# A network of two mLSTM layers and a neighbourhood-attention block: filler steps paused, the last norm in halves, weight blocks handed over by pieces

**Profile.** The page is one execution under the profiler, slowest core; times in us unless marked ns, Lnnn a source line. Parts: engine busy times, 40 slices in busy tenths (PEclk is TensorE's granted clock), DMA queues, the critical chain, the costliest instruction groups (busy, mean ns, idle before and its releaser), DMA issues.

```text
span 2610.8 us, 31103 instructions
## 1 busy us (share of the span) xinstructions
PE 2414.1 (92%) x12253; PEld 1918.8 (73%) x12253; DVE 1024.6 (39%) x2016; ACT 1019.2 (39%) x1751; POOL 1077.5 (41%) x604
## 2 busy tenths in 40 slices
PE   5999978999999999887999999997999888999997
PEld 2777646977777888764797777786787566888886
DVE  1678843141011179984323111224311682103322
ACT  2335564443223242557444332324322673322323
POOL 1347733423343434773443343343442322444443
PEclk7999988999999999999999999999999999999998
DMA  5644301334445233220133344323122111343321
GB/s 209 201 165 131 111 17 33 113 129 162 161 163 178 96 107 97 80 74 17 34 114 112 113 138 137 113 81 121 49 77 55 49 22 49 98 128 97 97 97 49
DMA packets 166690, 265.89 MB, mean 102 GB/s; under 512 B 28304, under 2 KB 52368, under 8 KB 166544
## 3 DMA queue, kind: packets, MB, share of 16 engines
q1 hardware_dynamic: 158192, 249.54, 29.8%
q10 hardware_dynamic: 8352, 14.35, 1.6%
HBM read 255.46 MB, written 8.39 MB: 101 GB/s over the span
## 4 chain that ended last, share of the span: by engine, by line
PE 76%; DVE 9%; ACT 7%; POOL 3%; issue 3%; DMA 1%; SPq 0%; ACTq 0%; DVEq 0%; POOLq 0%
PE bank L598 22%; PE bank L600 22%; PE bank L599 22%; DVE bank L2013 3%; DVE acc L2043 2%; PE bank L568 2%; POOL w_lo L2398 2%; PE bank L707 1%; POOL conv_acc L2460 1%; PE bank L1022 1%; PE bank L847 1%; PE bank L580 1%; PE bank L1008 1%; DMA w_raw<-in_w_ada 1%; ACT w_hi L1205 1%
## 5 line engine op out<-in xcount | busy, mean ns | idle before, releaser
L2398 POOL TENSOR_TENSOR w_lo<-w_raw,w_hi 128x1024 fp32r<-128x1024 f32 x336 | 796.9, 2394 | 1096.8 <-ACT w_hi L1205 1096.2
L598 PE MATMUL bank<-h_hi,w_lo 128*128 128x512 f32 (+1 forms) x1856 | 726.4, 391 | 49.9 <-POOL w_lo L2398 23.2
L599 PE MATMUL bank<-h_lo,w_hi 128*128 128x512 f32 (+1 forms) x1856 | 702.3, 378 | 0.0
L600 PE MATMUL bank<-h_hi,w_hi 128*128 128x512 f32 (+1 forms) x1856 | 702.2, 378 | 0.0
L1205 ACT ACTIVATE w_hi<-w_raw 128x1024 fp32r<-128x1024 f32 x344 | 341.4, 1040 | 784.6 <-PE bank L600 756.1
L598 PEld LDWEIGHTS bank<-h_hi,w_lo 128*128 128x128 f32 x1856 | 354.3, 191 | 160.2 <-issue 83.1
L600 PEld LDWEIGHTS bank<-h_hi,w_hi 128*128 128x128 f32 x1856 | 354.3, 191 | 65.4
L599 PEld LDWEIGHTS bank<-h_lo,w_hi 128*128 128x128 f32 x1856 | 355.2, 191 | 62.9 <-issue 3.4
L2013 DVE SCALAR_TENSOR_TENSOR bank<-a_pad,params,bank 128x512 f32<-128x512 f32 x406 | 275.9, 751 | 1.9
L598 PE MATMUL bank<-f_hi,w_lo 128*128 128x512 f32 (+1 forms) x576 | 215.2, 374 | 3.5 <-DVE columns L1818 2.4
L600 PE MATMUL bank<-f_hi,w_hi 128*128 128x512 f32 (+1 forms) x576 | 210.8, 366 | 0.0
(11 more groups left out here) (299 smaller groups left out, 3406.0 us busy)
## 6 DMA issues: line engine op xcount, KB each, us to landing
w_raw<-in_w_ff SPq DMA_DIRECT2D x128, 512.0 KB, 4.5
w_raw<-in_w_in SPq DMA_DIRECT2D x112, 512.0 KB, 3.7
w_raw<-in_w_ada SPq DMA_DIRECT2D x96, 512.0 KB, 4.8
w_raw<-in_w_in SPq DMA_DIRECT2D x64, 256.0 KB, 3.2
w_raw<-in_w_out SPq DMA_DIRECT2D x32, 512.0 KB, 3.3
w_raw<-in_w_mod SPq DMA_DIRECT2D x24, 512.0 KB, 5.8
x_spill<-x_all ACTq DMA_DIRECT2D x3, 2048.0 KB, 8.3
x_old<-x_spill ACTq DMA_DIRECT2D x2, 2048.0 KB, 8.9
```

Of the source, the lines that this page charges most:

```text
L598: pe.e.matmul(ps, w_lo[t][:, c0:c0 + P], hi, start=first, stop=False, skip_group_check=True)
L599: pe.e.matmul(ps, w_hi[t][:, c0:c0 + P], lo, start=False, stop=False, skip_group_check=True)
L600: return pe.e.matmul(ps, w_hi[t][:, c0:c0 + P], hi, start=False, stop=last, skip_group_check=True)
L2398: pool.e.tensor_tensor(w_lo[t][:, place], raw[s][:, 0:size], w_hi[t][:, place].bitcast(F32), ALU.subtract).then_inc(raw_free[s], 1)
```

**Old kernel.**

| What | Value |
|---|---|
| Median of 3 runs | 2603.74 us (2602.95 to 2610.06) |
| Profiled execution | 2612.12 us |
| its span | 2610.8 us |
| TensorE busy | 2414.1 us, 92% of the span |
| Vector, Scalar, GpSimd busy | 39%, 39%, 41% |
| Mean granted clock of TensorE | 0.967 |

**Reference program.**

```
for l in range(2):
    mod = silu(c) @ w_ada[l] + b_ada[l]            # six rows: shift, scale, gate
    h = rms_norm(x, g_pre_mix) * (1 + sc) + sh
    u = h @ w_in[l]                                # x_m, z, glu_a, glu_b
    h_m = sigmoid(z) * group_norm(mlstm(q, k, v, gates))          # 4 heads of 256
    a   = silu(group_norm(conv31(glu_a * sigmoid(glu_b))))
    x = x + gt_mix * rms_norm(concat(h_m, a) @ w_out[l], g_post_mix)
    f = square(relu(h2 @ w_ff1[l])) @ w_ff2[l]     # h2: the norm of x, modulated
    x = x + gt_mlp * rms_norm(f, g_post_mlp)
# the second block
z_a, b_gate, c_gate, x_in, q, k, v, z_b, g_a, g_b = split(h @ w_in_2)
attn = neighbourhood_attention(rope(q), rope(k), v, k_ctx, v_ctx, rpb)   # 16 heads of 64
y_a = (silu(z_a) * b_gate * conv3(c_gate * x_in)) @ w_out_conv
y_b = (silu(z_b) * attn) @ w_out_attn
y = (sigmoid(g_a) * y_a + sigmoid(g_b) * y_b) @ w_o
out = x + gt * rms_norm(y, post_g)
```

**Patch.** Five things are changed.

1. Weight blocks by pieces. In `gemm_steps` every block but the last of a group is done in two rounds: k-steps 0 and 1 of the four tiles, then 2 and 3. Each round awaits one piece, and marks that piece as read. `read_by` has an entry for each piece, and Scalar's copy of a piece waits for that entry. The first block of a seam's next group marks its pieces too. In such a block the products for the modulation (`gemv_products`) come after two k-steps of the first tile, where they came after four.
2. `w_out` late. For the first group of `w_out` each bank is taken at its tile's first k-step, and not all four at once; its blocks stay whole.
3. `g_b` in parts. `GATE_PARTS` names the tiles that are done together: in the first group (0, 1), (2), (3), in the second (0), (1), (2, 3). A part runs over the first block for all its tiles, then over the second, and awaits the blocks one at a time. In the second group Scalar and GpSimd turn to the next block (`feed.ahead`) in the middle of the part (2, 3).
4. The pause. `gate_step` puts a filler step into iterations with u % 4 < 3 for u below 10, none into 10 to 13, one into each of 14 to 29, none into 30 and 31: 24 in all, as before.
5. The last norm in halves. The part of `seam` that makes a last group in halves is now `last_group`, and `w_o`'s second group uses it. Vector's residual comes in two halves, with the copies of two output banks behind each; the transposes of the first output bank stand beside the last tile, the second ahead of the second half's sum of squares, the other two behind it. The output tile `y_tok` has another place in memory.

```diff
+GATE_PARTS = (((0, 1), (2, ), (3, )), ((0, ), (1, ), (2, 3)))
+def gate_step(u):
+    return u % 4 < 3 if u < 10 else 14 <= u < 30
...
@@ gemm_steps (TensorE) @@
-                ps = [banks.take(bank(n), drained(n)) for n in tiles]
+                ps = [None if late else banks.take(bank(n), drained(n)) for n in tiles]
...
-                    block_ready(blk)
-                    for m in range(4):
-                        for k in range(4):
-                            yield
...
+                    whole = late or last_kh
+                    for ks in [range(4)] if whole else [range(2), range(2, 4)]:
+                        block_ready(blk, range(2) if whole else [ks[0] // 2])
+                        for m in range(4):
+                            for k in ks:
+                                yield
+                                if ps[m] is None:
+                                    ps[m] = banks.take(bank(tiles[m]), drained(tiles[m]))
...
+                            if m == 3 and not (last_kh and k == 3):
+                                done = block_read, (*blk, k)
+                                mm.then_inc(block_read.mark(*done[1]), 1)
+                            if m == 0 and ks[0] == 0:
+                                gemv_products()
...
+                        for n in (range(2) if whole else [ks[0] // 2]):
+                            read_by[blk, n] = done
...
@@ scalar_program, feed_piece @@
-                        before, which = read_by[split_keys[b - HL]]
+                        before, which = read_by[split_keys[b - HL], n]
...
@@ mixer, TensorE @@
-                                   lambda n: (y_copied, (f"mix{l}", n, 1)))
+                                   lambda n: (y_copied, (f"mix{l}", n, 1)), late=True)
...
@@ tile_steps (TensorE) @@
-                for blk in blocks:
-                    block_ready(blk)
-                for m in range(4):
...
+                for part in GATE_PARTS[group]:
+                    tiles = [4 * group + m for m in part]
+                    ps = [banks.take(bank(n), drained(n)) for n in tiles]
+                    for kh, blk in enumerate(blocks):
+                        block_ready(blk)
+                        for i, m in enumerate(part):
+                            for k in range(4):
...
@@ second (TensorE; the same line on Scalar, GpSimd and the queues) @@
-                    if u % 4 < 3 and u < len(work):
+                    if gate_step(u):
                         next(filler)
...
-                    gemm("w_o", g, DT, lambda k: (h_hi[k][:, :], h_lo[k][:, :], merged.at(k)), lambda n: ("w_o", n),
-                         lambda n: (y2_copied, (n,)))
-                finish_square("second")
+                gemm("w_o", 0, DT, merged_tile, lambda n: ("w_o", n), lambda n: (y2_copied, (n, 1)))
+                last_group(("w_o", DT, merged_tile, lambda n: ("w_o", n), lambda n, s: (y2_copied, (n, s))),
+                           {(0, 1): [(finish_half, "second", 0)], (1, 3): [(out_bank, 0)]})
+                out_bank(1)
+                finish_half("second", 1)
+                out_bank(2)
+                out_bank(3)
...
@@ second (Vector) @@
-                residual("second", y2, lambda n, _: y2_copied.at(n), g_2o, lambda n: x[n])
+                for s in range(2):
+                    residual("second", y2, lambda n, i: y2_copied.at(n, i), g_2o, lambda n: x[n], s)
+                    for j in (2 * s, 2 * s + 1):
+                        dve.wait_ge(*full.at("out", j, 0))
+                        dve.e.tensor_copy(y_tok[:, j, 0:512], banks.of["out", j, 0][:, :]).then_inc(out_dve.mark(j), 1)
```

More of the change, by code:

```diff
@@ L710, in square_half, with half, last_group @@
                     banks.release(bank)
-            def seam(c, last, c2, first, beside=None):
+            def half(ps, blk, m, k, operand, s, start, stop):
+                hi, lo, ready = operand
+                pe.wait_ge(*ready)
+                return three(ps, slot_of[blk], 512 * k + P * m, hi[:, HALF[s]], lo[:, HALF[s]], start, stop)
+            def last_group(last, beside_b):
                 key, kt, rhs, bank, drained = last
                 n_kh = kt // 4
[L718 to L721, removed]
                 def take_pairs(s):
@@ new lines, in tile_steps, with out_bank @@
+                feed.prefetch()
+            def out_bank(j):
+                for half in range(2):
+                    ps = banks.take(("out", j, half), ((out_dve, out_act)[half], (j,)))
+                    for f in range(4):
+                        n = 4 * half + f
+                        pe.wait_ge(*x_new.at("second", n, j // 2))
+                        m = pe.e.transpose(ps[:, f * P:(f + 1) * P], x[n][:, j * P:(j + 1) * P], ident[:, :])
+                    m.then_inc(banks.close(("out", j, half)), 1)
@@ L1179, in tensor_program @@
             second()
-            for j in range(N_CH):
-                for half in range(2):
-                    ps = banks.take(("out", j, half), ((out_dve, out_act)[half], (j,)))
-                    for f in range(4):
-                        n = 4 * half + f
-                        pe.wait_ge(*x_new.at("second", n, 1))
-                        m = pe.e.transpose(ps[:, f * P:(f + 1) * P], x[n][:, j * P:(j + 1) * P], ident[:, :])
-                    m.then_inc(banks.close(("out", j, half)), 1)
         head_scores = {}
@@ L1795, in scalar_program @@
             second()
-            for j in range(N_CH):
-                act.wait_ge(*full.at("out", j, 1))
-                act.wait_ge(*full.at("w_o", DT - 1))
-                act.e.activation(y_tok[:, j, 512:1024], banks.of["out", j, 1][:, :], ACT.Copy).then_inc(
-                    out_act.mark(j), 1)
         def attn_free(n):
@@ L2384, in vector_program @@
             second()
-            for j in range(N_CH):
-                dve.wait_ge(*full.at("out", j, 0))
-                dve.e.tensor_copy(y_tok[:, j, 0:512], banks.of["out", j, 0][:, :]).then_inc(out_dve.mark(j), 1)
         def pool_program():
```

170 lines of the change are left out of this document (97 added, 73 removed).

**Forecast.** TensorE works through nearly the whole span, so a change gains at most the waits it ends, plus clock losses behind them. From 2603.74 us, -9.3 - 6.9 - 1.5 + 3.6 - 4 - 5.9 = -24.0 gives 2579.7, told as 2580; range 2568 to 2592.

**Outcome.** Faster: a run takes 1.2% less time than it did.

The changed kernel takes 2573.41 us (median of 4 runs, 2571.92 to 2579.89) against 2605.09 us of the kernel before in the same comparison (4 runs, 2602.95 to 2610.06): 31.7 us less, a ratio of 0.9881 with a 95% interval of 0.9858 to 0.9903. The forecast was 24.0 less and 2580, the range 2568 to 2592. The profiled execution took 2573.12 us, its span 2571.8. That is 39.0 less than the profiled span of before, which belonged to an execution 7 us above its median, while this one lies at its own.

The account below looks back on a forecast made before the run.

Parts of the forecast that it names:

- z_b and g_b: Starts of z_b and g_b: TensorE's idle time and the half-clock stretch behind it go, -9.3 and -6.9 us.
- The cover of 8 steps: End of g_b: its first block is free with 8 steps, 5.4 us, still to do, covering the split of z_b's first block.
- The attention: Pause of the filler steps around iteration 10: scores of iteration 11 come 3.4 us earlier, fillers move elsewhere; net -1.5 us.
- Rival 1: Attention: the pause gives all it looks like, nothing holds iteration 11's scores; 9.9 us go instead of 1.5, time 2571; chance 0.09.
- One sign of being wrong: Attention: a granted clock below 1.00 in iterations 11 to 30 would show the prediction wrong.
- Rival 4: Attention: clock falls while the filler rests, iterations 10 to 13, and does not recover there; slower, 2622 at 12 iterations; chance 0.05.
- w_out: Head of w_out, both layers: wait moves behind seven steps to the transposes, half clock falls on w_out's own steps; +3.6 us.
- Rival 2: w_out: its waits go altogether, 9.4 us and the clock, because y_t is early; -14 for +3.6, time 2562; chance 0.05.
- Pieces elsewhere: Shorter split waits, mostly in the mixers, 1.5 us; seams 1.2; GpSimd's rotation 1.3; together -4 us, from 0 to -10.
- The rotation: GpSimd's rotation, queued behind two splits, awaited 5.5 us by TensorE: 1.3 us of that wait saved.
- The last norm: End of kernel: halves put 3 us in TensorE's way but shorten the residual and output copies behind; -5.9 us, from -9 to -2.

**Why the prediction was right, and where its sum was off.**

**z_b and g_b** came as reckoned: -9.4 (the -13.9 of the last stage without the 4.5 that the end gives) and -7.1 for -9.3 and -6.9. The cover of 8 steps was the right quantity, and with 4 steps in its place (tiles one at a time) the waits came back at 1.91 and 4.16 us.

**The attention** came to -1.6 for -1.5, and the experiment gives it to the pause. But one step was wrong. I had the scores of iteration 11 wait for L2187 (now L2233). They did not; the transposes behind them did, since banks are taken in turn, and without the filler step the one that L2233 frees falls to the transposes:

```profile
2043.89 1.01 PE L1015 MATMUL bank<-k,q 64*128 64x256 f32 x4
...
2047.31 0.70 PE L1015 MATMUL bank<-k,q 64*128 64x256 f32 x4
...
2048.78 3.20 DVE L2226 TENSOR_SCALAR prob<-prob,misc 128x512 f32<-128x512 f32 x2
...
2051.91 0.68 DVE L2233 COPY q<-bank 128x512 f32<-128x512 f32 x1
2052.64 1.97 PE L1025 MATMUL bank<-ident,prob 128*128 128x128 f32 x8 [4.20 <-DVE q L2233]
```

The scores of iteration 11 start 3.42 us after those of 10, and the stall of 4.20 comes behind them. What holds L2233 up is the one named, Vector's normalisation at 3.20 beside GpSimd's splits. From iteration 9 to 12 TensorE now takes 21.2 us for 24.0, 2.8 less where I had 3.4, and so the size nearly held. Rival 1 had its premise, for nothing holds the scores of iteration 11, but not its gain.

One sign of being wrong that the prediction named did appear: the granted clock fell below 1.00 in iterations 11 and 12, behind this stall.

```profile
2052.60:2056.40 3.80, 3.76 (x24) 3.14 (x24) 3.23 (x14) 2.25 (x9) 1.42 (x2) 0.50 0.39 131
2056.40:2059.00 2.60, 2.60 (x16) 1.83 (x15) 0.54 (x2) 0.72 (x2) 0.00 (x0) 0.65 0.26 51
```

About 2.8 us are lost there. The sum had no clock in this term, although before the change a stretch at 0.67 stood behind the filler's wait of 5.58 as well (2074.6 to 2079.8, 1.7 lost). Rival 4 wanted the clock to stay down while the filler rests, and there it fell: from 2059 to 2149 the clock was 1.00.

**w_out** is the term whose wait moved as forecast and whose size was wrong: +3.6 was forecast, +0.9 is the difference of the stages, and late or early taking makes a difference of 0.1. The wait did move behind the seven steps:

```profile
411.01 0.40 PE L606 MATMUL bank<-a_hi,w_hi 128*128 128x512 f32 x1
413.37 0.30 PE L872 MATMUL bank<-ident,y_t 128*128 128x128 f32 x1 [1.96 <-DVE y_t L1987]
414.78 0.33 PE L872 MATMUL bank<-ident,y_t 128*128 128x128 f32 x1 [1.11 <-DVE y_t L1987]
416.27 0.40 PE L872 MATMUL bank<-ident,y_t 128*128 128x128 f32 x1 [1.17 <-DVE y_t L1987]
416.99 1.33 PE L872 MATMUL bank<-ident,y_t 128*128 128x128 f32 x5 [0.31 <-DVE y_t L1987]
```

```profile
417.20:424.00 6.80, 6.80 (x28) 5.64 (x28) 2.81 (x5) 4.09 (x7) 4.87 (x4) 0.81 0.01 2
```

But it is not one wait of 6 us. Each of the first transposes waits for its own part of y_t, and is done as soon as that is there, so that only the last ones lie behind Vector's end, where before all eight did. w_out's next step starts 1.0 us behind the end of Vector's last y_t, where it starts 1.3 behind it in the kernel before and 1.9 in the run with early banks. The clock still fell behind the waits, to 0.81 over 6.80 us, 1.3 lost where I had 2.3; part of this falls on the transposes. Against the run with early banks the two nearly cancel. The order shown ahead of the prediction has `y_normed` on each of the first four transposes; I had read them as one wait. Rival 2 fell as reckoned: Vector runs through to its last y_t, which ends 10.1 us after its first operation of the stage before the change and 10.2 after it.

**Pieces elsewhere** is the other term that was off. The rotation gave 1.4 for 1.3, but the stage behind it, q, k and v of the second block, lost 2.5, for which the sum had nothing. The first 40 us of that stage, before and after:

```profile
1804.20:1824.20 20.00, 16.66 (x89) 12.75 (x89) 9.21 (x12) 6.67 (x11) 10.30 (x6) 0.98 0.24 72
1824.20:1844.20 20.00, 16.43 (x68) 12.43 (x67) 6.70 (x8) 8.23 (x17) 7.15 (x4) 1.00 0.18 54
```

```profile
1785.30:1805.30 20.00, 16.66 (x85) 12.80 (x85) 9.22 (x12) 5.92 (x10) 10.30 (x6) 0.92 0.29 92
1805.30:1825.30 20.00, 16.75 (x65) 12.52 (x63) 5.89 (x8) 8.30 (x17) 6.28 (x3) 0.91 0.18 53
```

The granted clock fell from 0.98 and 1.00 to 0.92 and 0.91. With whole blocks everywhere the two stages took 15.61 and 187.87, as before the change; with halves in x_m and the seams alone, 14.26 and 191.46. So the loss comes with the pieces at the seam, not with the halves in q, k and v, and the two stages together lost 1.1.

Of the waits in the mixers I had counted 1.5 us, since the blocks awaited are whole ones that Scalar reaches late. That was true of these waits, and the step that failed is to stop there: Scalar was late because Vector's L2043 was, and Vector because of a split that the halves bring forward by one piece. The in-projections gained 2.1 and 5.6. Whole blocks everywhere cost 12 us by the medians, of which the in-projections are 7.6 in the traces.

**The last norm** gave 4.5 to 4.6 for 5.9. Its parts, the timeline of after against the earlier trace rows:

```profile
2556.20 0.28 PE L606 MATMUL bank<-h_hi,w_hi 128*128 128x256 f32 x1
```

```profile
2560.32 0.87 DVE L1935 SCALAR_TENSOR_TENSOR y_second<-y_second,columns,bank 128x256 f32<-128x256 f32 x2 [2.67 <-ACT bank L1277]
...
2565.47 0.75 DVE L1928 TENSOR_TENSOR x_all<-x_all,y_second 128x256 f32<-128x256 f32 x2
...
2568.50 0.60 ACT L1814 ACTIVATE y_tok<-bank 128x512 f32<-128x512 f32 x1 [1.11 <-PE bank L1077]
```

From the residual's start to its end 5.9 us, as taken from the seam, and 5.6 from there to the end of the span, for 5.4. The matmuls, though, ended 4.6 later (2586.36 before, less the offset of 34.5 between the traces where w_o starts, is 2551.9; now about 2556.5), where I had added 3 and said 0 to 4. That is the mis-sized term, 1.6 of it. From there to the end of the span pass 15.3 us, 0.2 less than I took.

**The sum** of -24.0 and the -31.7 of the medians differ by 7.7. The in-projections (some 6) and w_out (2.7 to 3.5), less the tail (1.4), would make that up. But the stages add up to the -39.0 of the profiles, and this reckoning leaves out others: the MLPs and seams gave 6.6 for the 1.2 forecast, 2.6 lie ahead of the first matmul, and q, k and v lost 2.5. How the 7.3 us between profiles and medians are spread over the stages is not known, so that the forecast fell inside its range by terms off in both directions is partly luck.

**What to carry over.**

Giving back a buffer in pieces can pay where nobody waits for that buffer: it moves the work that refills it away from an engine that the same work slows down. When a wait is put down to an engine that is late in its own order, follow that engine back one step more, to what made it late. And a wait that is moved should be looked at instruction by instruction: four small waits, with work between them, are not one large one. Last, a stage that gets shorter should be read together with the one behind it: the rotation's gain was lost there to the clock.

**What the runs showed of the hardware.**

The same instructions can take different times by where the clock falls. The heads of layer 0 are alike in all the changed kernels, yet took 92.17 us (g_b's tiles one at a time), 94.51 (the changed kernel) and 97.05 (only x_m in halves), with a granted clock of 0.93, 0.91 and 0.89 over that stage:

```profile
308.33:400.50 92.17, 75.06 (x298) 43.64 (x291) 46.65 (x123) 65.34 (x126) 31.69 (x26) 0.93 0.07 22
```

```profile
313.88:410.93 97.05, 78.22 (x298) 45.90 (x291) 46.65 (x124) 65.39 (x126) 31.28 (x25) 0.89 0.05 16
```

The number of matmuls is equal (298), Vector's and Scalar's busy time too. In this stage TensorE has many idle times of 1 to 3 us, and whether the clock falls in one of them differs from program to program. That is worth up to 5 us in one stage, as much as most terms of the sum, and it is not decided here what sets it. The 2.6 us more in layer 1's heads behind whole x_m blocks, and the 1.9 more there after the change (a clock of 0.90 for 0.92), are in a stage of this kind; I did not test them.
